# Weight preparation by plain fp32 loads and casts on VectorE and GpSimd, modulation first, gates behind the first retention

## The edit

Each weight block of 1024 x 512 (for `Wd`, 1024 or 768 rows) is now fetched in two halves of up to 1 MB fp32, by plain loads into SBUF staging areas of 8 KB per partition. Four areas are in use for the first 28 blocks. These 56 halves come by SyncE's queue, and VectorE casts them: blocks of the modulation, of step 0's `Wi` and of the gates straight into the ring, those of `Wo` and `gu` 0 to 6 in place. GpSimd's queue then stores the bf16 copies to DRAM. The last ten blocks (`gu` 7 to 10 and `Wd`) are loaded, cast and stored by GpSimd during step 0. The order of weights is the eight modulation blocks, then `F_ORDER`, in which the four gate blocks stand near the end. `casts_at` sets behind which projection group or retention segment each cast stands in VectorE's program. The gates' matmuls move from the start to the end of step 0's retention. The bias rows of `b_ada` are loaded whole instead of block by block. The Hankel load, the small tables and the x rows are ordered anew around this. The rest of the diff gives the staging areas their room, adds the waits that this needs, and spreads GpSimd's stores of a step over its projection groups (`pool_x_part`).

```diff
 N_SEG = 24
+ADA_BLOCKS = (0, 1, 2, 3, 6, 7, 8, 9, 4, 5, 10, 11)
+
+
+F_ORDER = ((("Wi", 0, 1), 0), (("Wi", 0, 0), 1), (("Wi", 0, 2), 2), (("Wi", 0, 5), 3), (("Wi", 0, 4), 0), (("Wo", 0), None), (("Wi", 0, 6), 1),
+           (("Wo", 1), None), (("gu", 0), None), (("Wi", 0, 3), 2), (("gu", 1), None), (("gu", 2), None), (("gu", 3), None), (("gu", 4), None),
+           (("ada", 8), 0), (("ada", 9), 3), (("ada", 10), 1), (("ada", 11), 2), (("gu", 5), None), (("gu", 6), None))
+TAIL_ORDER = tuple(("gu", k) for k in range(7, 11)) + tuple(("Wd", half, bi) for half in range(2) for bi in range(3))
+
...
+        self.xn0 = self.ret[:, 0:8, :].rearrange("p (s a) c -> p s (a c)", s=4)
+        xo32 = self.xo[:].rearrange("p s c -> p (s c)")
+        ff32 = self.ffT[:, 6:22, :].rearrange("p k t -> p (k t)").bitcast(F32)
+        ret32 = self.ret[:].rearrange("p k c -> p (k c)").bitcast(F32)
+        self.stages = tuple(t[:, 2048 * k:2048 * k + 2048] for t in (xo32, ff32, ret32) for k in range(2))
...
             put(("ada", n), n % 4)
-        for cb in (1, 0, 2, 5, 4, 6, 3):
-            put(("Wi", 0, cb), X_SLOT[cb])
+            self.halves += [(("ada", n), 0), (("ada", n), 1)]
+        for key, slot in F_ORDER:
+            if slot is not None:
+                put(key, slot)
+            self.halves += [(key, 0), (key, 1)]
+        self.first_tail = len(self.halves)
+        for key in TAIL_ORDER:
+            self.halves += [(key, 0), (key, 1)]
         for i in range(NS):
...
+    def stage_of(self, e):
+
+        n = e - self.first_tail
+        if n < 0:
+            return e % 4, e - 4 if e >= 4 else None
+        if n < 8:
+            return (0, 1, 4, 5)[n % 4], (self.first_tail - 4 + n % 4 if n < 2 else None if n < 4 else e - 4)
+        return 4 + n % 2, self.first_tail + 4 + n % 4 + 0 if n < 10 else e - 2
+
+    def casts_at(self, x):
+
+
+        first = 16
+        at = lambda e: 0 if e < first + 4 else (8 * (e - first)) // 5 - 2 if e < first + 28 else X_COUNT + 2 * (e - first - 28)
+        return [e for e in range(first + 4, self.first_tail) if at(e) == x]
 
     def step_weights(self, i):
...
         m, ps = self.m, self.ps
+        w.wait_ge(*m.at("brow mod"))
         w.wait_ge(*m.at("consts"))
         w.wait_ge(*m.at("memsets"))
         w.wait_ge(*m.at("lam"))
...
         pe.matmul(ps[0:4, 6, 0:384], lhsT=self.rbt[:, :], rhs=self.lg[0:32, 0, 0:384], start=True, stop=True).then_inc(*m.inc("pe_setup", ("pu",)))
-        hk = self.et[:, 0:2, :].rearrange("p a (b c) -> p (a b) c", c=256)
-        w.wait_ge(*m.at("hk"))
-        for h in range(4):
-            w.wait_ge(*self.freed(h % 2, ("Mh relative", h)))
...
                 w.wait_ge(*m.at("w", ("ada", n)))
-                w.wait_ge(*m.at("brow", n))
                 for e in range(4):
                     c = half * 4 + e
                     for k in range(8):
                         pe.matmul(psmv[:, kind, c, :], lhsT=view[:, k, e * 128:(e + 1) * 128], rhs=self.scT[:, k, :], start=k == 0, stop=False)
-                    mm = pe.matmul(psmv[:, kind, c, :], lhsT=self.browb[0:1, e * 128:(e + 1) * 128], rhs=self.onesf[0:1, 0:3], start=False, stop=True)
+                    mm = pe.matmul(psmv[:, kind, c, :], lhsT=self.brow_mod[0:1, 512 * n + e * 128:512 * n + (e + 1) * 128], rhs=self.onesf[0:1, 0:3], start=False, stop=True)
                 mm.then_inc(*m.inc("pe_mod", ("w used", ("ada", n)), ("mod", n)))
                 n += 1
+                if n == 4:
+                    self.pe_hankel(pe, w)
...
 
     def tensor_program(self, pe, w):
         self.pe_setup(pe, w)
-        self.pe_gates(pe, w, "P", 8, 128)
         for kind in "FO":
             for p in range(4):
                 self.pe_norm_pair(pe, w, f"{kind}0", p, 4 + p % 2)
@@ -926,6 +979,7 @@
             self.pe_group(pe, w, 0, x)
         for k in range(N_SEG):
             self.pe_late(pe, w, -1, k)
+        self.pe_gates(pe, w, "P", 8, 128)
         for i in range(NS):
             self.pe_step(pe, w, i)
...
     def scalar_program(self, act, w):
         self.act_setup(act, w)
-        self.act_gates(act, w, "P", 128)
+        for n in range(8):
+            self.act_early_norm(act, w, f"{'FO'[n // 4]}0", n % 4, n)
         for kind in "FO":
-            for s in range(4):
-                self.act_early_norm(act, w, f"{kind}0", s, s if kind == "F" else 4 + s)
             for p in range(4):
                 self.act_norm_pair(act, w, f"{kind}0", p, 4 + p % 2, 1, 0)
         for x in range(12):
@@ -1335,6 +1402,7 @@
             self.act_group(act, w, 0, x)
         for k in range(N_SEG):
             self.act_late(act, w, -1, k)
+        self.act_gates(act, w, "P", 128)
         for i in range(NS):
             self.act_step(act, w, i)
...
         cT = self.cT
         w.wait_ge(*m.at("crow T"))
         dve.tensor_copy(out=cT[:].rearrange("p k v -> p (k v)"), in_=ps[:, 5, 0:40]).then_inc(*m.inc("dve_setup", ("cT",)))
         w.wait_ge(*m.at("cT"))
         dve.tensor_copy(out=self.scT[:], in_=cT[:, :, 0:3]).then_inc(*m.inc("dve_setup", ("scT",)))
+        for e in range(16):
+            self.dve_cast(dve, w, e)
+            if e % 2 == 1:
+                n = e // 2
+                self.dve_early_norm(dve, w, f"{'FO'[n // 4]}0", n % 4, n)
+            if e == 9:
+                self.dve_tables(dve, w)
...
+    def dve_cast(self, dve, w, e):
+
+
+        m = self.m
+        key, half = self.halves[e]
+        stage, _ = self.stage_of(e)
+        w.wait_ge(*m.at("f32", e))
+        if key in self.place:
+            before = self.before[key]
+            if before is not None:
+                w.wait_ge(*m.at("w used", before))
+                if before[0] == "Wi":
+                    w.wait_ge(*m.at("Wi", before[2]))
+            out = self.wring[:, self.place[key], 2048 * half:2048 * half + 2048]
+        else:
+            out = self.half_bf16(e)
+        src = self.stages[stage]
+        if key not in self.place:
+            src = src.rearrange("p (a c) -> p a c", a=2)
+        done = (("w", key),) if half == 1 and key in self.place else ()
+        dve.tensor_copy(out=out, in_=src).then_inc(*m.inc("dve_cast", ("cast", e), *done))
...
@@ -1812,16 +1922,20 @@
 
     def vector_program(self, dve, w):
         self.dve_setup(dve, w)
-        for kind in "FO":
-            for s in range(4):
-                self.dve_early_norm(dve, w, f"{kind}0", s, s if kind == "F" else 4 + s)
-        for x in range(12):
-            self.dve_qk_group(dve, w, 0, x)
-            if x % 4 == 3:
-                self.dve_qk_finish(dve, w, 0, x)
-        for x in range(12, X_COUNT):
-            self.dve_group(dve, w, 0, x)
+        for e in range(16, 20):
+            self.dve_cast(dve, w, e)
+        for x in range(X_COUNT):
+            for e in self.casts_at(x):
+                self.dve_cast(dve, w, e)
+            if x < 12:
+                self.dve_qk_group(dve, w, 0, x)
+                if x % 4 == 3:
+                    self.dve_qk_finish(dve, w, 0, x)
+            else:
+                self.dve_group(dve, w, 0, x)
         for k in range(N_SEG):
+            for e in self.casts_at(X_COUNT + k):
+                self.dve_cast(dve, w, e)
             self.dve_late(dve, w, -1, k)
         for i in range(NS):
             self.dve_step(dve, w, i)
...
+    def pool_store_half(self, pool, w, e):
+
+        m = self.m
+        key, half = self.halves[e]
+        stage, _ = self.stage_of(e)
+        if key[0] == "ada":
+            return
+        w.wait_ge(*m.at("cast", e))
+        if key[0] == "Wi":
+            if half == 1:
+                pool.dma_start(out=self.Wi[key[2]], in_=self.w_view(self.place[key])).then_inc(*m.landed(f"dma_Wi{self.place[key]}", ("Wi", key[2])))
+            return
+        if key[0] == "Wd":
+            k0, k1 = self.wd_half(key, half)
+            dst, done = self.Wd[key[1]][:, k0:k1, :], key + (half,)
+        else:
+            dst, done = {"Wo": self.Wo, "gu": self.Wgu}[key[0]][key[1]][:, 4 * half:4 * half + 4, :], (key[0], key[1], half)
+        dst = dst.rearrange("p k c -> p (k c)").rearrange("p (a c) -> p a c", a=2)
+        pool.dma_start(out=dst, in_=self.half_bf16(e)).then_inc(*m.landed(f"dma_st{stage}", ("stored", e), ("ready",) + done))
...
+    def load_half(self, e, engine, w, queue="f"):
+
+        m = self.m
+        key, half = self.halves[e]
+        stage, before = self.stage_of(e)
+        if before is not None:
+            old = self.halves[before][0]
+            w.wait_ge(*m.at("cast" if old in self.place else "stored", before))
+        elif stage >= 4:
+            w.wait_ge(*m.at("ret o", 0, 3))
+            w.wait_ge(*m.at("S", 0))
+        dst = self.stages[stage]
+        four = slice(512 * half, 512 * half + 512)
+        if key[0] == "gu":
+            view = dst.rearrange("p (k c) -> p k c", c=512)
+            cut = slice(key[1] * 256, key[1] * 256 + 256)
```

(146 more changed lines are left out.)

128 lines of the change are left out of this document (80 added, 48 removed).

## The computation

```python
mod = jnp.einsum('bd,de->be', jax.nn.silu(c), w_ada) + b_ada        # (B, 6*1024)
shift1, scale1, gate1, shift2, scale2, gate2 = jnp.split(mod[:, None, :], 6, axis=-1)
h = rms_norm(x, g_norm1) * (1.0 + scale1) + shift1
z = jnp.einsum('bld,de->ble', h, w_in)                              # w_in (1024, 3584)
qa, ka, va, qr, kr, vr, gr = jnp.split(z, SPLITS, axis=-1)
...
o = jnp.concatenate([oa.reshape(B, L, H_A * DV_A), orr], axis=-1)   # attention, retention
x = x + gate1 * jnp.einsum('ble,ed->bld', o, w_out)                 # w_out (1024, 1024)
h2 = rms_norm(x, g_norm2) * (1.0 + scale2) + shift2
ff = jax.nn.silu(jnp.einsum('bld,df->blf', h2, w_ff_gate)) * jnp.einsum('bld,df->blf', h2, w_ff_up)
x = x + gate2 * jnp.einsum('blf,fd->bld', ff, w_ff_down)            # D_FF = 2816
```

## The kernel as it stood

| what | value |
|---|---|
| time, median of 3 runs | 4146.72 us |
| time of the profiled execution | 4137.45 us |
| its span, slowest core (core 4) | 4135.9 us |
| PE busy | 3356.3 us (81%) |
| DVE busy | 1272.7 us (31%) |
| ACT busy | 1977.5 us (48%) |
| POOL busy | 304.1 us (7%) |
| first group of the step 0 projection on the chain | at 227.29 us |
| first attention tile of step 0 on the chain | at 413.26 us |
| first feed-forward matmul of step 0 on the chain | at 624.29 us |
| VectorE, 128x1024 fp32 to bf16 with a scale (L1460), mean | 764 ns |

### Its profile

The page is one execution under the profiler, slowest core; times in us unless marked ns, Lnnn a source line. Parts: engine busy times, 40 slices in busy tenths (PEclk is TensorE's granted clock), DMA queues, the critical chain, the costliest instruction groups (busy, mean ns, idle before and its releaser), DMA issues.

```text
span 4135.9 us, 60145 instructions; the slowest of 8 cores (4088.4 to 4135.9 us)
## 1 busy us (share of the span) xinstructions
PE 3356.3 (81%) x20862; PEld 1396.3 (34%) x20862; DVE 1272.7 (31%) x2503; ACT 1977.5 (48%) x3033; POOL 304.1 (7%) x484
## 2 busy tenths in 40 slices
PE   0464719878979998989898979989899899998655
PEld 0332204424433442344223432244322443223233
DVE  0043504434434442334214431244212442113121
ACT  0134412463266337732785158832788317882033
POOL 1012101001000100010000110010000100000000
PEclk9996859999989999999999999999999999998856
DMA  9745985334531543254313551245312442123536
GB/s 121 134 110 139 142 119 168 131 125 143 176 121 65 156 157 127 68 148 168 122 58 104 175 173 58 67 143 183 122 58 67 143 161 89 59 77 122 150 98 225
DMA packets 242755, 513.91 MB, mean 124 GB/s; under 512 B 38660, under 2 KB 180171, under 8 KB 214816
## 3 DMA queue, kind: packets, MB, share of 16 engines
q1 hardware_dynamic: 128352, 326.27, 24.0%
q0 software_dynamic: 114112, 183.80, 20.3%
HBM read 506.01 MB, written 86.78 MB: 143 GB/s over the span
## 4 chain that ended last, share of the span: by engine, by line
PE 70%; ACT 9%; DMA 7%; DVE 5%; issue 5%; another core or an unknown queue 4%; SPq 0%; ACTq 0%; DVEq 0%; POOL 0%; POOLq 0%
PE psall L722 13%; PE psall L584 11%; PE psall L705 9%; PE psall L871 8%; PE psall L875 7%; PE psall L892 5%; PE psall L741 4%; ACT s_ffT L1293 3%; PE psall L857 3%; PE psall L751 2%; DMA s_ktb<-KT 2%; PE psall L582 1%; DMA s_browb<-b_ada 1%; DMA kp<-s_kvf 1%
## 5 line engine op out<-in xcount | busy, mean ns | idle before, releaser
L1293 ACT ACTIVATE s_ffT<-psall 128x1024 bf16<-128x1024 f32 (+3 forms) x1024 | 959.6, 981 | 246.1 <-PE psall L705 165.0
L722 PE MATMUL psall<-s_ffT,s_vsb 128*128 128x512 bf16 (+2 forms) x2304 | 692.9, 383 | 0.5 <-ACT s_ffT L1293 0.2
L705 PE MATMUL psall<-s_qT,s_ktb 64*128 64x512 bf16 (+2 forms) x2304 | 452.2, 387 | 156.6 <-ACT s_ffT L1293 75.0
L584 PE MATMUL psall<-s_wring,s_hO 128*128 128x512 bf16 x1536 | 390.4, 406 | 2.5 <-DVE s_et L1539 1.9
L871 PE MATMUL psall<-s_hN,s_wring 128*128 128x512 bf16 (+1 forms) x1584 | 347.8, 364 | 17.7 <-DMA s_wring<-Wgu 9.8
L1305 ACT ACTIVATE s_lg<-psall 128x512 f32<-128x512 f32 (+1 forms) x198 | 110.0, 556 | 515.2 <-PE psall L871 511.2
L892 PE MATMUL psall<-s_wring,s_ffT 128*128 128x512 bf16 (+1 forms) x1452 | 343.9, 386 | 2.5 <-DMA s_wring<-Wd 2.5
L875 PE MATMUL psall<-s_hN,s_wring 128*128 128x512 bf16 (+1 forms) x1584 | 344.1, 361 | 0.0
L705 PEld LDWEIGHTS psall<-s_qT,s_ktb 64*128 64x128 bf16 x2304 | 118.9, 93 | 539.8 <-issue 539.1
L1681 DVE SCALAR_TENSOR_TENSOR psall<-s_Mh,s_dco,psall 128x256 f32<-128x256 f32 x60 | 29.4, 489 | 859.5 <-PE psall L705 859.5
L1780 DVE TENSOR_TENSOR s_ffT<-psall,s_lg 128x512 bf16<-128x512 f32 (+1 forms) x198 | 126.5, 639 | 423.4 <-PE psall L875 392.1
(11 more groups left out here) (241 smaller groups left out, 3408.9 us busy)
## 6 DMA issues: line engine op xcount, KB each, us to landing
s_wring<-Wgu SPq DMA_DIRECT2D x99, 1024.0 KB, 5.9
s_wring<-Wi SPq DMA_DIRECT2D x63, 1024.0 KB, 5.9
s_ktb<-KT SPq DMA_DIRECT2D x288, 128.0 KB, 2.0
s_vsb<-VS SPq DMA_DIRECT2D x288, 128.0 KB, 2.0
s_wring<-Wd SPq DMA_DIRECT2D x36, 1024.0 KB, 6.7
s_rt<-rope POOLq DMA_DIRECT2D x96, 256.0 KB, 4.3
s_wring<-Wo SPq DMA_DIRECT2D x18, 1024.0 KB, 7.0
s_wring<-w_ada POOLq DMA_DIRECT2D x16, 1024.0 KB, 12.7
```

Of the source, the lines that this page charges most:

```text
L584: mm = pe.matmul(ps[:, b, :], lhsT=hT[:, k, g * 128:(g + 1) * 128], rhs=W[:, k, :], start=k == 0, stop=k == 7)
L705: mm = pe.matmul(self.ps[:, b, c0:512], lhsT=self.ktb[half, n % KV, cut], rhs=self.qT[half, h, c0:512], start=True, stop=True)
L722: mm = pe.matmul(ps[:, 4 + k, c0:512], lhsT=self.vsb[:, n % KV, cut], rhs=self.P[:, g % RING, k, c0:512], start=first, stop=last)
L1293: act.activation(out=self.P[:, g % RING, :, c0:512], in_=ps[:, b0:b0 + 2, c0:512], func=AF.Exp, scale=0.125, bias=bias).then_inc(*m.inc("a ...
```

## A guess before measuring

The prediction took waits for casting transfers to bound the first 620 us. Earlier projection, longer projection and retention, moved gates and the lost feed-forward wait gave about 115 us, less 10: 105 us, so 4042 us, range 3985 to 4100.

## Timing with the edit

Change in run time: -2.5%.

The changed kernel took 4040.73 us (4036.81 to 4046.54, 4 runs) against 4146.66 us. The ratio is 0.9747, with a 95% interval from 0.9728 to 0.9766. In a second set it took 4036.19 us, ratio 0.9730 (0.9697 to 0.9763). So it is faster by about 105 us.

A forecast was written before the change was run, and what follows sets the result against it.

The forecast's parts named there:

- Plain loads are cheaper: First 620 us, weight fetching: plain loads move 341 MB per ms, a lone 1 MB load about 200, the casting queue 142.
- the 200 and 341: Plain-load rates in MB per ms, giving 172 to 294 us for the first 56 halves, 59 MB.
- a cast block of 12.2 us becomes two halves of 3 to 5 us each: Weight fetching: each casting block of 12.2 us is replaced by two half loads of 3 to 5 us each.
- The projection starts near 110 us: Start of step 0: 16 modulation halves take 60 to 80 us, projection starts near 110 instead of 227, 117 us gained.
- 75 us more for projection and retention, 20 us for the gates: Projection to attention: 75 us longer from sharing queues with loads and stores, 20 us for moved gates' matmuls; attention near 390.
- The 95 us wait before the feed-forward falls away: Before step 0's feed-forward: the wait of 95 us on the chain goes away.
- 95 less 10: The 95 us feed-forward wait gained, less 10 us for ring waits, filled late, and casts in VectorE's order.
- VectorE has room: VectorE: casts of 2048 elements cost about 1.5 us each, 84 us for 56 casts, and fit in.
- The other side, 4127 us: All cores read fp32 at 200 MB per ms, projection and retention reach about 490 us; gain only 20 us.

## Looking back

### Why the time was foreseen and the reason was not

The changed kernel took 4040.73 us and the prediction was 4042. Its sum was 105 us, and the trace shows 104 us up to the first feed-forward matmul. But the main reason that it gave, that plain loads are cheaper than casting transfers, was wrong. So the close match is in part luck.

**The main cause, as measured: the order, not the kind of transfer.** A kernel with the new order, in which every weight still came by the old casting transfers, took 4016.02 us, 0.9667 of the time before (0.9636 to 0.9698). That is all of the gain and some more. Then the order was split. One kernel had its front alone: modulation first, step 0's `Wi` blocks cast straight into the ring, bias rows whole and gates behind the first retention, but the later casts (`Wo`, `Wgu`, `Wd`) still in one row. It took 4056.88 us (0.9776, interval 0.9691 to 0.9861), and step 0's feed-forward started at 518.0 us, against 619.2 before and 515.1 in the change. So the front alone brings about what the change brings. With nothing changed but the casts of `Wo` and `Wgu`, spread over the projection, the kernel took 4121.48 us (0.9925). The spreading on top of the front adds 12 us by the start of feed-forward and 40 us by the medians, with intervals that overlap, so its size is open.

In the kernel before, GpSimd's single queue carried casts, x rows, stores and tables in program order. At the start, TensorE waited 66.5 us for a table whose 6 KB transfer stood behind seven casts of `Wi`, and the four gate blocks came ahead of a projection that doesn't need them. The 19 later casts were issued only from 393.24 us on, behind x rows that waited for VectorE. So the DMA engines were idle for 131 of the first 624 us, most of it before attention (shares of 0.44 and 0.45 from 200 to 400 us), and full when TensorE then waited 97.8 us, for a store of keys (the KTs store) that stood behind those casts. In the new order with casting transfers 34 of 491 us were idle, in the change 61 of 507.

**"Plain loads are cheaper" is the step that failed.** By the bytes that arrive it was right: 296 MB per ms for SyncE's queue, between the 200 and 341 that the prediction took as bounds, against 142 for the casting queue before. But the step counted a cast byte by its bf16 size, took a queue in which only about 39 of 60.83 MB were casts (an estimate: 37.5 blocks of 1.05 MB were issued), and took fetching by halves for a saving. A block is 2 MB in fp32 and 1 MB in bf16, and the copy to DRAM comes as a store of its own. In the first 500 us the change moved 135.14 MB where the kernel with casts in the same order moved 80.78. Transfer time up to feed-forward (DMA share times length) was 446 us (0.88 of 507) in the change, 457 us (0.93 of 491) with the casts in the same order, and 493 us before, so 36 of the 47 us that the change saves there come without plain loads. The claim that a cast block of 12.2 us becomes two halves of 3 to 5 us each fell too: a half took 10.8 to 12.6 us to land, with several in flight.

**The projection starts near 110 us: it started at 104.7 in the median, 119 us earlier than before.** The size was right (117 forecast). The cheaper loads had no part in it: with casting transfers in the new order it started at 104.9 us. The prediction's own row gives the same, since eight casting blocks at 12.2 us are 98 us (an estimate). What mattered is that eight blocks stand ahead of the projection and not nineteen.

**75 us more for projection and retention, 20 us for the gates: together 95, measured 96.** The stretch went from 180.7 to 276.9 us. The prediction had no working for the 75 and the 20, so that they fit this closely is luck in part. Storing the bf16 copies twice, 17 MB more, made the stretch 42 us longer (attention at 424.1 and not 381.6 us), so stores cost time there, as the step said. Whether by their bytes or by their place in line stays open. With the casting transfers the stretch was 275.3 us (380.2 less 104.9), so this loss doesn't belong to the kind of transfer either. With the later casts kept in their row, and so mostly behind this stretch, it was 217.4 us (321.4 less 104.0): about 58 of the 96 us are the weights that are now fetched in it.

**"The 95 us wait before the feed-forward falls away" came true, from another cause.** The prediction laid it to slow casts. The trace shows a line of waits: TensorE for ScalarE, ScalarE for the buffer of keys, the buffer for a store that was issued behind 19 blocks of casts and landed 86.6 us after that. The stretch from attention to feed-forward got 81 us shorter, where 85 were forecast (95 less 10). With the front of the order alone a wait of 85.2 us was still there, and feed-forward started as early as in the change, because attention started at 321.4 us. The Trainium skill, "DMA: Bandwidth & Descriptors", section "Two DMAs through the same engine are not ordered", says that descriptors within one queue of a DMA engine start in order. Its section "Queues, rings and completion order" says that an engine goes round between the queues that have work. The trace agrees: the KTs store waited out what stood ahead of it in GpSimd's queue, while SyncE's two loads of Wgu into the ring, issued from 489 us on beside those casts, landed after 11.7 us in the median.

**"VectorE has room" holds in the main.** A cast of 128x2048 took 1.22 us where 1.5 were estimated. With 46 us more of them the feed-forward start moved by 12 to 15 us. The time was 4053.95 us in two executions, with an interval of the ratio (0.9709 to 0.9822) that holds the change's, so it can't tell a small cost from none.

**The other side, 4127 us, didn't come.** It had loads at 200 MB per ms and attention near 490 us. The loads ran at 296 MB per ms with all cores reading, and attention started at 381.6 us. What slower loads would have cost, no run shows.

Which part of the front brings how much (the Hankel table out of the casts, step 0's `Wi` straight into the ring, the bias rows loaded whole, the gates moved) wasn't run apart. TensorE's waits before were 66.5 us for the table and 33.5 us for bias rows.

### What to carry to other kernels

When a wait has no name on the chain, ask the buffer: who frees it, when was that transfer issued, and how long did it take to land against the median of its kind. A transfer that needs 3.7 us and lands after 86.6 us isn't slow, it stands in line. And look for stretches in which the DMA engines are idle: here the later casts could have run there, but stood behind loads that waited for VectorE.

Compare ways to fetch by the time that the DMA engines spend (share times length) and not by bytes per us. A way that moves twice the bytes at twice the rate has won nothing. And test the order apart from the means: here the new order, without the new loads, was enough.

### What the runs showed of the hardware

Fetching all weights by casting transfers from fp32 to bf16 cost the DMA engines about as much as fetching them by plain fp32 loads and storing the bf16 copies: 457 against 446 us of transfer time up to feed-forward on core 4, 463 against 446 in the median of the cores, with the same other traffic.

GpSimd's queue isn't slow in itself. With plain transfers in it, it moved 66.07 MB in 41.3% of 500 us in the changed kernel, 320 MB per ms, as fast as SyncE's queue (296). With casts in it, it moved 142 and 164, counted by the bf16 bytes that arrive. The Trainium skill, "DMA: Bandwidth & Descriptors", section "Rules for kernel authors", says that transfers from SP, ACT and GpSimd run on the same 16 DMA engines, so that spreading them brings no bandwidth. These numbers agree: the two queues shared the engines, with 41.3% and 46.5% of their time. What a second queue did bring here is another place in line.

GpSimd's cast of 128x2048 from fp32 to bf16 took 1.9 us in the mean, VectorE's 1.22 us. The line is from the changed kernel's groups of GpSimd, 370 to 620 us:

```profile
L2122 POOL CAST s_xo<-s_xo 128x2048 bf16<-128x2048 f32 x3 | 5.7, 1905 | 0.0
```
